# A decode step of a hybrid-attention kernel: value products placed ahead of the maxima and the gate tile, and the output weights' loads tied to the last value pages

## The chip, the core and the metric

The kernel runs on one core of a Trainium2 chip. The metric is device time in microseconds (us) from start to end of one execution; lower is better. The core's engines each follow a program of their own in order, and wait for one another through semaphores: TensorE (PE: matrix products), VectorE (DVE), ScalarE (ACT), GpSimd (POOL), and SyncE (SP), which here only issues transfers from memory (DMA). ACT and POOL issue transfers as well.

## What is computed

One layer of a decoder on 256 prompt tokens and on 8 decode sequences of 4 new tokens each, in float32. Two attentions run side by side on the same normalised input, and the part that matters here is the decode attention over cached pages:

```
h  = rmsnorm(x);  qa,ka,va, qd,kd,vd = split(h @ w_in)
oa = block-sparse attention   # decode: 4 blocks of 256 cached keys, the 3 with the highest q . mean(k) kept, + own keys
ob = differential attention   # softmax(q1 k1) - lam * softmax(q2 k2), then a norm per head
g  = sigmoid(h @ w_gate);  x = x + (ga * (oa @ w_out_a) + gb * (ob @ w_out_b)) @ w_out
x  = x + conv_ffn(rmsnorm(x));  y = rmsnorm(x)
```

Each decode sequence reads 8 pages of 128 rows from each of four caches (keys and values of either attention) by a page table: 4.19 MB of keys and 4.19 MB of values per sequence.

## The kernel before, in words

Every engine's order is written out by hand; nothing reorders it. After the input projections comes a loop of 8 steps, `b` = 0 to 7 (`LAST` = 7), one per decode sequence. It is a software pipeline: in step b the scores of sequence b+1 are made and turned into probabilities while the values of sequence b are multiplied. Two other jobs are threaded through it in pieces: the prompt's attention (`p_half(u)`, one piece of one head's scores, softmax and product) and the gate product `h @ w_gate` (`p_gate(m)`, one tile of 128 rows). In step b, u is 3 + 2b.

The pieces of a step, and their lines in the profile:

- `s_keys(b+1)` on TensorE, L654: the products of queries with the key pages. It waits until VectorE has transposed all 8 key pages (`s_turn_keys`, L1092, four pages at a time, in two places of a step).
- `s_stats` and `s_select` on VectorE (L1195 to L1219), with two small turns on TensorE (`s_stats`, L661 and L662): scores with bias, the block to drop, block maxima.
- `p_gate(u)` on TensorE: 8 matrix products, L516 with `hT`, into bank 7; ScalarE copies the tile out (`take_gate`, L882). Each gate tile waits for the copy of the one before.
- `s_maxima(b+1)` on TensorE (L666) brings the maxima back to all rows; `s_row_maxima` on VectorE (L1224 to L1228) forms the row maximum; `s_exp` on ScalarE (L905) takes the exponentials; `s_probs` on VectorE (L1236) turns them.
- `s_sums(b)` on TensorE (L673), and `s_values(b)` (L689, L692): the row sums, and the products with the value pages. The last one of these raises `v_used`, for which SyncE waits before it issues the 16 value pages of the next sequence (`load_v`, L383).
- `s_scale(b)` on VectorE (L1244 to L1248) divides by the row sums; it waits for `v_used`. `s_turn_out(b)` on TensorE (L698) and `s_take(b)` on VectorE (L1257 to L1260) bring the result into `oT`.

SyncE issues the key pages of sequence b+2 when `s_keys(b+1)` is done (`scored`, L378), so its queue alternates keys and values. ScalarE issues the gate weights after every second gate tile, and at the end of step 6 the attention output weights `w_out_a` and `w_out_b` (2 MB each, L803). After the loop TensorE multiplies `oT` by these two (L516 with `oT`).

On ScalarE a step reads, in this order and in both kernels:

```python
p_half(u)
p_gate(u)                      # take_gate: the copy of the gate tile
if b < LAST:
    s_exp(b + 1, 1 - e)        # waits for the row maxima
    shuffle(b + 1, 1 - e)
p_half(u + 1)
p_gate(u + 1)
```

Of the kernel before, what the change touches and what calls it, by code (L numbers as in the profile page):

```python
# [31 lines left out]
P = 128  # L32
# [3 lines left out]
DB, T = 8, 4  # L36
# [19 lines left out]
LAST = DB - 1  # L56
# [63 lines left out]
def first(i):  # L120

    return isinstance(i, int) and i == 0
# [29 lines left out]
def build(nc, a, out):  # L152
    with ExitStack() as ctx:
# [3 lines left out]
        def sem(name):  # L157
            return ctx.enter_context(nc.semaphore(name))
# [100 lines left out]
        v_in = [sem(f"v_in{s}") for s in range(2)]  # L259
# [64 lines left out]
        def slot4(s):  # L324
            return wbuf[:, s, :].rearrange("p (k n) -> p k n", k=4)

        def slot_gate(s):
            return wbuf[:, s, 0:2048].rearrange("p (k n) -> p k n", k=8)
# [173 lines left out]
        def _(pe):  # L502
# [9 lines left out]
            def tile(bank, weights, moving, opens=True, stop=True, after=None, signal=normed):  # L512
                for k, (w, x) in enumerate(zip(weights, moving)):
                    if after is not None:
                        pe.wait_ge(signal, after + k + 1)
                    last = mm(ps[:, bank, 0:TOK], w, x, start=(opens and k == 0),  # L516
                              stop=(stop and k == len(moving) - 1))
                return last
# [115 lines left out]
            def p_gate(m):  # L634

                if m == 0:
                    pe.wait_ge(q_copied, 2)
                if m < 16:
                    pe.wait_ge(w_in[m // 2 % 2], W_GATE + 16 * (m // 4 + 1))
                    pe.wait_ge(in_taken, 4 + T_GATE + m)  # L640
                    tile(7, [slot_gate(m // 2 % 2)[:, k, m % 2 * P:m % 2 * P + P] for k in range(DT)], h
                         ).then_inc(tile_ready, 1)

            def s_keys(b):

                if b >= 1:
                    pe.wait_ge(stats_ready, b)
                pe.wait_ge(z_ready, b * 8 + 8)
                pe.wait_ge(k_turned, b * NPG + NPG)
                for kind in range(2):  # L650
                    for m in range(4):
                        for q in range(4):
                            c0 = ZK * kind + 2 * ZH * q + 32 * m
                            last = mm(ps[32 * q:32 * q + 32, 0, HALF * kind:HALF * kind + HALF], Z[:, c0:c0 + 32],  # L654
                                      kblocks[:, :, kind, 4 * q + m, :], start=(m == 0), stop=(m == 3))
                last.then_inc(scored, 1)
# [12 lines left out]
            def s_sums(b, e):  # L669
                if not first(b):  # L670
                    pe.wait_ge(o_taken, b * 4)
                pe.wait_ge(s_exped, b * 2 + 2)
                mm(ps[:, 3, 400:402], con[:, C_SUMR:C_SUMR + P], rowsum[:, e], start=True, stop=True  # L673
                   ).then_inc(s_summed, 1)

            def s_values(b, e):

                def o(kind, par):
                    x = ROWS * (2 * kind + par)
                    return ps[x:x + ROWS, 2, :]  # L680

                pe.wait_ge(pt_act, b + 1)
                pe.wait_ge(pt_pool, (b + 1) * 8)
                for kind in range(2):
                    pe.wait_ge(v_in[kind], b * P + P)
                for g in range(0, NPG, 2):
                    for par in range(2):
                        for kind in range(2):
                            mm(o(kind, par), PT[:, e, kind, g + par, :], vals[:, kind, g + par, :], start=(g == 0),  # L689
                               stop=(par == 1 and g == NPG - 2))  # L690
                for kind in range(2):
                    last = mm(o(kind, 0), PT[:, e, kind, NPG, :], vnat[:, 2, kind, :], start=False, stop=True)  # L692
                last.then_inc(v_used, 1)
# [16 lines left out]
            for b in range(DB):  # L710
                u, e = 3 + 2 * b, b % 2
                if b < LAST:
                    s_keys(b + 1)
                p_half(u)
                if b < LAST:
                    s_stats(b + 1)
                p_gate(u)
                if b < LAST:
                    s_maxima(b + 1)
                s_sums(b, e)  # L720
                s_values(b, e)
                p_half(u + 1)
                s_turn_out(b)
                p_gate(u + 1)
# [74 lines left out]
        def _(act):  # L799
            fn, copy = nc.scalar.activation, nc.scalar.copy  # L800

            def load(s, dst, src):
                act.dma_start(dst, src).then_inc(w_in[s], 16)  # L803
# [129 lines left out]
            for b in range(DB):  # L933
                u, e = 3 + 2 * b, b % 2
                p_half(u)
                p_gate(u)
                if b < LAST:
                    s_exp(b + 1, 1 - e)
                    shuffle(b + 1, 1 - e)
                p_half(u + 1)  # L940
                p_gate(u + 1)
                if b == 6:
                    act.wait_ge(p_biased, 32)
                    load(0, slot4(0), w_oa_v)
                    load(1, slot4(1), w_ob_v)
            act.wait_ge(in_taken, 4 + T_OA)
# [80 lines left out]
        def _(dve):  # L1027
# [176 lines left out]
            def s_select(b):  # L1204

                dve.wait_ge(stats_turned, b + 1)
                vec_own.add(v.tensor_copy(allsum, ps[:, 1, 0:NBLK]))
                own(v.tensor_reduce(mx.rearrange("p (q r) -> p q r", q=4),
                                    ps[0:10, 1, P:2 * P].rearrange("p (q j r) -> p q r j", q=4, j=QUADS), AX.X, ALU.max))
                v.tensor_copy(mxb.rearrange("p (q j) r -> p q j r", q=4),  # L1210
                              mx.rearrange("p (q r) -> p q r", q=4).unsqueeze(2).broadcast_to([10, 4, QUADS, 8])
                              ).then_inc(max_ready, 1)
                own(v.tensor_reduce(low, allsum, AX.X, ALU.min))
                own(v.scalar_tensor_tensor(out=order, in0=allsum, scalar=low, in1=con[:, C_VEC + 3:C_VEC + 7],
                                           op0=ALU.is_equal, op1=ALU.mult))
                own(v.tensor_reduce(worst, order, AX.X, ALU.max))
                own(v.tensor_scalar(pen, order, worst, MASKED, ALU.is_equal, ALU.mult))
                s0 = S[:, 0, 0:HALF].rearrange("p (n i) -> p n i", n=NBLK)
                v.tensor_tensor(s0, s0, pen.unsqueeze(2).broadcast_to([P, NBLK, 64]), ALU.add).then_inc(m_ready, 1)  # L1219

            def s_row_maxima(b):

                dve.wait_ge(max_turned, b + 1)
                vec_own.add(v.tensor_copy(fmax.rearrange("p k n -> p (k n)"), ps[:, 1, 256:266]))  # L1224
                vec_own.wait(dve)
                own(v.tensor_tensor(fmax[:, 0, 0:NBLK], fmax[:, 0, 0:NBLK], pen, ALU.add))
                own(v.tensor_reduce(rowmax, fmax, AX.X, ALU.max))
                v.tensor_scalar(negmax, rowmax, -1.0, None, ALU.mult).then_inc(m_ready, 1)  # L1228
# [10 lines left out]
            def s_scale(b):  # L1239

                dve.wait_ge(s_summed, b + 1)
                for kind in range(2):
                    rows = slice(64 * kind, 64 * kind + 64)
                    vec_own.add(v.reciprocal(owt[rows, 0:1], ps[rows, 3, 400 + kind:401 + kind]))  # L1244
                vec_own.wait(dve)
                own(v.tensor_tensor(owt[:, 1:2], owt[:, 0:1], rweight, ALU.mult))
                dve.wait_ge(v_used, b + 1)
                v.tensor_scalar(On, ps[:, 2, :], owt[:, 1:2], None, ALU.mult).then_inc(on_ready, 1)  # L1248
# [27 lines left out]
            for b in range(DB):  # L1276
                u = 3 + 2 * b
                if b < LAST:
                    dve.wait_ge(scored, b + 2)
                    s_stats(b + 1)  # L1280
                p_half(u)
                if b < LAST:
                    s_select(b + 1)
                    s_row_maxima(b + 1)
                    s_probs(b + 1)
                if b + 2 < DB:
                    s_turn_keys(b + 2, range(0, 4))
                s_scale(b)
                p_half(u + 1)
                s_take(b)  # L1290
                if b + 2 < DB:
                    s_turn_keys(b + 2, range(4, 8))
                if b == LAST:
                    p_half(u + 2)
# [121 lines left out]
```

## Time and profile before

| what | before |
|---|---|
| time, median of 3 runs (lowest, highest) | 715.96 us (714.9, 716.22) |
| the profiled execution's own time | 715.37 us |
| its span, first to last instruction | 713.4 us |
| TensorE busy | 608.7 us (85%) |
| VectorE busy | 356.9 us (50%) |
| ScalarE busy | 221.6 us (31%) |
| mean granted TensorE clock | 0.929 of full |
| read from memory | 135.14 MB |

The profile is of one execution. Its own time is 2.0 us longer than its span (start and end of the program lie around it) and 0.6 us under the median. Busy shares are means over stages with different limits; the loop of decode steps that the change touches lies between 158 and 378 us of the span.

### The profile page before, as it was taken

To read this page: it belongs to the slowest core of one execution; us is meant where nothing else is said; L and a number is where in the kernel's file an instruction comes from. 1 tells how busy PE (TensorE), PEld (TensorE's weight loads), DVE (VectorE), ACT (ScalarE), POOL (GpSimd) and SP (SyncE) were. 2 spreads that over 40 slices of the span, in tenths; PEclk is the share of its full clock that TensorE was granted. 3 is DMA by queue.
4 is the path that set the end of the run, shared out by engine and by line. 5 is a ranking of instruction groups with operands and counts; after the bars stand their busy time and mean duration, and the time that the engine had idled before them with its cause. 6 is when DMAs were issued, how large, how long until landed. Compare 5 with 4: busy or idle time off the path is not lost.

```text
span 713.4 us, 10250 instructions
## 1 busy us (share of the span) xinstructions
PE 608.7 (85%) x3762; PEld 486.5 (68%) x3762; DVE 356.9 (50%) x760; ACT 221.6 (31%) x502; POOL 62.1 (9%) x168
## 2 busy tenths in 40 slices
PE   2559999879797878889539899599999998999994
PEld 1359999655555446556217677499999998777773
DVE  0373761475674767767305632657778785100004
ACT  1343342432121221221502002357566574000101
POOL 0050000612111121120100000300000000000000
PEclk9869999998899999898759999799999999999997
DMA  5778973996998988995651333616355452334401
GB/s 167 207 98 244 356 230 115 319 324 241 358 348 316 331 312 297 378 338 210 249 222 26 118 119 118 199 55 218 118 183 170 126 191 81 85 101 161 154 8 66
DMA packets 101416, 141.91 MB, mean 199 GB/s; under 512 B 13057, under 2 KB 58113, under 8 KB 101380
## 3 DMA queue, kind: packets, MB, share of 16 engines
q1 hardware_dynamic: 48308, 73.96, 31.9%
q10 hardware_dynamic: 51968, 63.97, 26.5%
q0 software_dynamic: 1104, 3.54, 1.4%
q8 instruction: 18, 0.29, 0.2%
q14 instruction: 18, 0.15, 0.1%
HBM read 135.14 MB, written 6.30 MB: 198 GB/s over the span
## 4 chain that ended last, share of the span: by engine, by line
PE 69%; DVE 18%; DMA 3%; ACT 3%; SPq 3%; issue 2%; ACTq 1%; POOL 0%; DVEq 0%; POOLq 0%
PE ps L516 25%; PE ps L537 11%; PE ps L539 10%; PE ps L538 10%; DVE arena_k L1092 7%; PE ps L654 5%; SPq L383 2%; PE ps L509 2%; PE ps L689 1%; DMA arena_v<-in_cache_diff_v 1%; DMA wbuf<-in_w_up 1%; DVE arena_s L1297 1%; DVE hT L1082 1%; PE ps L698 1%; ACT arena_s L905 1%
## 5 line engine op out<-in xcount | busy, mean ns | idle before, releaser
L537 PE MATMUL ps<-xhi,whi 128*128 128x288 f32 x352 | 106.1, 301 | 5.7 <-POOL xlo L443 5.7
L538 PE MATMUL ps<-xlo,whi 128*128 128x288 f32 x352 | 104.7, 298 | 0.0
L539 PE MATMUL ps<-xhi,wlo 128*128 128x288 f32 x352 | 104.4, 297 | 0.0
L516 PE MATMUL ps<-arena_q,wbuf 128*128 128x288 f32 x352 | 87.3, 412 | 3.4 <-DVEq L1375 3.4
L516 PEld LDWEIGHTS ps<-arena_q,wbuf 128*128 128x128 f32 x352 | 67.8, 193 | 22.6 <-DVEq L1375 3.6
L516 PE MATMUL ps<-hT,wbuf 128*128 128x288 f32 x256 | 76.0, 457 | 0.5 <-ACT arena_q L882 0.5
L1092 DVE STREAM_TRANSPOSE arena_k<-arena_k 128x1024 f32<-128x1024 f32 x64 | 74.3, 1211 | 3.2 <-DMA arena_k<-in_cache_diff_k 3.2
L537 PEld LDWEIGHTS ps<-xhi,whi 128*128 128x128 f32 x352 | 66.7, 189 | 7.2 <-issue 6.1
L537 PE MATMUL ps<-xhi,phi 128*128 128x288 f32 x192 | 58.0, 302 | 13.5 <-DVE plo L1097 13.5
L539 PEld LDWEIGHTS ps<-xhi,wlo 128*128 128x128 f32 x352 | 67.2, 191 | 0.0
L538 PEld LDWEIGHTS ps<-xlo,whi 128*128 128x128 f32 x352 | 67.0, 190 | 0.0
L516 PEld LDWEIGHTS ps<-hT,wbuf 128*128 128x128 f32 x256 | 54.4, 218 | 16.5 <-issue 0.7
L1319 DVE TENSOR_TENSOR wlo<-wbuf,whi 128x1024 fp32r<-128x1024 f32 x44 | 53.7, 1220 | 13.3 <-ACT whi L816 13.3
L538 PE MATMUL ps<-xlo,phi 128*128 128x288 f32 x192 | 57.7, 300 | 0.0
L539 PE MATMUL ps<-xhi,plo 128*128 128x288 f32 x192 | 57.4, 299 | 0.0
L816 ACT CAST whi<-wbuf 128x1024 fp32r<-128x1024 f32 x44 | 46.8, 1064 | 5.8 <-DMA wbuf<-in_w_up 5.8
L689 PE MATMUL ps<-arena_v,arena_s 128*32 128x512 f32 x256 | 31.5, 636 | 19.4 <-DMA arena_v<-in_cache_diff_v 19.4
L537 PEld LDWEIGHTS ps<-xhi,phi 128*128 128x128 f32 x192 | 37.0, 193 | 13.7 <-issue 13.7
L1378 DVE TENSOR_TENSOR xT<-xT,ps 128x288 f32<-128x288 f32 x8 | 3.6, 454 | 82.0 <-PE ps L516 82.0
L1097 DVE TENSOR_TENSOR plo<-wbuf,phi 128x1024 fp32r<-128x1024 f32 x24 | 30.2, 1264 | 26.0 <-ACT phi L841 26.0
L1347 DVE SCALAR_TENSOR_TENSOR arena_k<-arena_k,vnat 128x304 f32<-128x304 f32 x44 | 23.5, 534 | 33.0 <-ACT arena_k L992 32.1
L654 PE MATMUL ps<-arena_k,arena_s 128*32 128x256 f32 x512 | 32.2, 408 | 7.8 <-DVE arena_k L1092 7.8
(188 smaller groups left out, 860.0 us busy)
## 6 DMA issues: line engine op xcount, KB each, us to landing
wbuf<-in_w_up ACTq DMA_DIRECT2D x22, 1024.0 KB, 7.7
arena_k<-in_cache_moba_k SPq DMA_DIRECT2D x64, 256.0 KB, 5.2
arena_k<-in_cache_diff_k SPq DMA_DIRECT2D x64, 256.0 KB, 5.7
arena_v<-in_cache_moba_v SPq DMA_DIRECT2D x64, 256.0 KB, 4.8
arena_v<-in_cache_diff_v SPq DMA_DIRECT2D x64, 256.0 KB, 6.4
wbuf<-in_w_in ACTq DMA_DIRECT2D x6, 2048.0 KB, 11.8
wbuf<-in_w_down ACTq DMA_DIRECT2D x8, 1408.0 KB, 6.2
wbuf<-in_w_gate ACTq DMA_DIRECT2D x8, 1024.0 KB, 9.1
```

Of the source, the lines that this page charges most:

```text
L383: sp.dma_start(vals[:, kind, g, :], page(name, ids[g])).then_inc(v_in[kind], 16)
L516: last = mm(ps[:, bank, 0:TOK], w, x, start=(opens and k == 0), stop=(stop and k == len(moving) - 1))
L537: mm(ps[:, q, 0:TOK], high[:, q, k, :], xhi[:, k, :], start=(k == 0), stop=False)
L538: mm(ps[:, q, 0:TOK], high[:, q, k, :], xlo[:, k, :], start=False, stop=False)
L539: last = mm(ps[:, q, 0:TOK], low[:, q, k, :], xhi[:, k, :], start=False, stop=(k == DT - 1))
L654: last = mm(ps[32 * q:32 * q + 32, 0, HALF * kind:HALF * kind + HALF], Z[:, c0:c0 + 32], kblocks[:, :, kind, 4 * q + m, :], start=(m == 0) ...
L689: mm(o(kind, par), PT[:, e, kind, g + par, :], vals[:, kind, g + par, :], start=(g == 0), stop=(par == 1 and g == NPG - 2))
L816: copy(whi[:, q], up_weights(par, q)).then_inc(w_high, 1)
L1092: v.transpose(keys[:, g, :], keys[:, g, :]).then_inc(k_turned, 1)
L1097: v.tensor_tensor(plo[:, q], slot8(n % 2)[:, :, q * P:q * P + P], phi[:, q].bitcast(F32), ALU.subtract).then_inc(p_split, 1)
L1319: v.tensor_tensor(wlo[:, q], up_weights(par, q), whi[:, q].bitcast(F32), ALU.subtract).then_inc(w_split, 1)
L1347: vec_own.add(v.scalar_tensor_tensor(out=y, in0=e[:, 1:1 + CONV], scalar=taps[:, 17:18], in1=y, op0=ALU.mult, op1=ALU.add))
```

## The change

Three edits. On TensorE, in each step, `s_sums(b)` and `s_values(b)` come first after `s_stats(b+1)`, then the maxima, then the gate tile (before: gate tile, maxima, sums, values). On VectorE `s_scale(b)` moves from behind the first four key pages' transposes to a place ahead of `s_row_maxima(b+1)`. On ScalarE the loads of `w_out_a` and `w_out_b` move from the end of step 6 to the end of step 7 and wait until all pages of the second value cache have landed (`v_in[1]`). SyncE's and GpSimd's programs are the same.

```diff
--- before.py
+++ after.py
@@ -714,11 +714,11 @@
                 p_half(u)
                 if b < LAST:
                     s_stats(b + 1)
-                p_gate(u)
+                s_sums(b, e)
+                s_values(b, e)
                 if b < LAST:
                     s_maxima(b + 1)
-                s_sums(b, e)
-                s_values(b, e)
+                p_gate(u)
                 p_half(u + 1)
                 s_turn_out(b)
                 p_gate(u + 1)
@@ -939,8 +939,9 @@
                     shuffle(b + 1, 1 - e)
                 p_half(u + 1)
                 p_gate(u + 1)
-                if b == 6:
+                if b == LAST:
                     act.wait_ge(p_biased, 32)
+                    act.wait_ge(v_in[1], P * DB)
                     load(0, slot4(0), w_oa_v)
                     load(1, slot4(1), w_ob_v)
             act.wait_ge(in_taken, 4 + T_OA)
@@ -1281,11 +1282,12 @@
                 p_half(u)
                 if b < LAST:
                     s_select(b + 1)
+                s_scale(b)
+                if b < LAST:
                     s_row_maxima(b + 1)
                     s_probs(b + 1)
                 if b + 2 < DB:
                     s_turn_keys(b + 2, range(0, 4))
-                s_scale(b)
                 p_half(u + 1)
                 s_take(b)
                 if b + 2 < DB:
```

TensorE, from the key statistics of step 6 to the prompt's next scores; `stats,con` are the small turns, `hT,wbuf` the gate tile, `arena_v,arena_s` and `vnat,arena_s` the value products:

```order
 L662 MATMUL ps<-con,stats 10x128
-L516 MATMUL ps<-hT,wbuf 128x288 x8
-L666 MATMUL ps<-con,stats 128x10
-L673 MATMUL ps<-stats,con 128x2
-L689 MATMUL ps<-arena_v,arena_s 32x512 x16
-L692 MATMUL ps<-vnat,arena_s 32x512 x2
+L673 MATMUL ps<-stats,con 128x2
+L689 MATMUL ps<-arena_v,arena_s 32x512 x16
+L692 MATMUL ps<-vnat,arena_s 32x512 x2
+L666 MATMUL ps<-con,stats 128x10
+L516 MATMUL ps<-hT,wbuf 128x288 x8
```

The sums and the value products pass both the gate tile and the maxima, and the gate tile is now the last of the group; steps 0 to 5 read alike.

VectorE in a step before, from the end of `s_select` to the prompt's next piece (L1224 to L1228 are the row maxima, L1236 the turn of the probabilities, L1092 four key pages, L1244 to L1248 `s_scale`):

```order
L1219 TENSOR_TENSOR arena_s<-arena_s,stats 128x256
L1224 COPY stats<-ps 128x10
L1226 TENSOR_TENSOR stats<-stats 128x4
L1227 TENSOR_REDUCE stats<-stats 128x2
L1228 TENSOR_SCALAR stats<-stats 128x2
L1236 STREAM_TRANSPOSE arena_s<-arena_s 128x576
L1092 STREAM_TRANSPOSE arena_k<-arena_k 128x1024 x4
L1244 RECIPROCAL stats<-ps 64x1 x2
L1246 TENSOR_TENSOR stats<-stats,small 128x1
L1248 TENSOR_SCALAR arena_s<-ps,stats 128x512
L1132 ISA arena_s<-ps,wbuf 128x256
```

And the same place after, where every line number is one higher:

```order
L1220 TENSOR_TENSOR arena_s<-arena_s,stats 128x256
L1245 RECIPROCAL stats<-ps 64x1 x2
L1247 TENSOR_TENSOR stats<-stats,small 128x1
L1249 TENSOR_SCALAR arena_s<-ps,stats 128x512
L1225 COPY stats<-ps 128x10
L1227 TENSOR_TENSOR stats<-stats 128x4
L1228 TENSOR_REDUCE stats<-stats 128x2
L1229 TENSOR_SCALAR stats<-stats 128x2
L1237 STREAM_TRANSPOSE arena_s<-arena_s 128x576
L1093 STREAM_TRANSPOSE arena_k<-arena_k 128x1024 x4
L1133 ISA arena_s<-ps,wbuf 128x256
```

The three rows of `s_scale` stand ahead of the row maxima, and the prompt's piece follows the four transposes directly.

ScalarE at the end of step 6 and in step 7 (L916 are copies of the last `shuffle`, L878 the copy of the prompt's last turned probabilities):

```order
 L916 COPY arena_s<-arena_s 32x18x8
 L916 COPY arena_s<-arena_s 32x2x8x8 x3
+L878 COPY arena_s<-ps 128x384
 L803 DMA wbuf<-in_w_out_a 128x4x1024
 L803 DMA wbuf<-in_w_out_b 128x4x1024
-L878 COPY arena_s<-ps 128x384
```

The two loads come one copy later, and wait there for the value pages; the sigmoid of all gate tiles is the next work behind them in both kernels.

## Rows read from the trace of the kernel before

**Rows 1.** Chain of waits, 216 to 247 us: start us, us, what.
```profile
216.83 3.69 PE ps L654 x64
...
225.57 5.57 PE ps L516 x16
...
231.15 0.33 PE ps L666 x2
...
234.26 4.51 DVE arena_k L1092 x4
```

**Rows 2.** Timeline of TensorE, VectorE, ScalarE, 279 to 303 us: start, us, engine, line.
```profile
281.79 4.04 PE L516 MATMUL ps<-hT,wbuf 128*128 128x288 f32 x16
...
285.87 0.40 ACT L882 COPY arena_q<-ps 128x288 f32<-128x288 f32 x1 [2.29 <-PE ps L516]
...
286.99 0.54 ACT L905 ACTIVATE arena_s<-arena_s,stats 128x288 f32<-128x288 f32 x1 [0.72 <-DVE stats L1228]
...
293.37 0.32 DVE L1244 RECIPROCAL stats<-ps 64x1 f32<-64x1 f32 x2
...
294.59 0.41 DVE L1132 CUSTOM_DVE_ANT_0 arena_s<-ps,wbuf 128x256 f32<-128x256 f32 x1
...
297.44 4.62 DVE L1092 STREAM_TRANSPOSE arena_k<-arena_k 128x1024 f32<-128x1024 f32 x4
...
302.66 3.66 PE L654 MATMUL ps<-arena_k,arena_s 128*32 128x256 f32 x64
```

**Rows 3.** Busy time by stretch: us, PE, PEld, DVE, ACT, POOL, clock, DMA, GB/s.
```profile
217.00:247.00 30.00, 24.14 (x174) 15.17 (x170) 18.76 (x51) 7.03 (x24) 4.22 (x16) 0.94 0.91 320
...
345.00:368.00 23.00, 3.15 (x21) 2.35 (x25) 3.31 (x13) 6.49 (x7) 0.68 (x3) 0.58 0.97 365
```

**Rows 4.** Timeline, 236 to 354 us: page issues, TensorE's two waits, the sigmoid.
```profile
236.23 3.65 SPq L383 DMA_DIRECT2D arena_v<-in_cache_moba_v  x8
...
240.01 4.29 SPq L383 DMA_DIRECT2D arena_v<-in_cache_diff_v  x8
...
240.04 1.10 PE L698 MATMUL ps<-con,arena_s 128*128 128x64 f32 x8 [1.74 <-DVE arena_s L1248]
...
246.76 0.59 PE L654 MATMUL ps<-arena_k,arena_s 128*32 128x256 f32 x5 [1.68 <-DVE arena_k L1092]
...
349.35 4.23 ACT L948 ACTIVATE arena_q<-arena_q 128x1152 f32<-128x1152 f32 x3
```

**Rows 5.** Timeline of TensorE at 158 and 606 us, one stretch between.
```profile
158.33 6.58 PE L654 MATMUL ps<-arena_k,arena_s 128*32 128x256 f32 x64 [4.01 <-DVE arena_k L1092]
...
158.00:161.00 3.00, 2.67 (x28) 1.49 (x32) 0.18 (x1) 0.00 (x0) 0.00 (x0) 0.50 0.06 17
...
606.73 5.59 PE L516 MATMUL ps<-arena_q,wbuf 128*128 128x288 f32 x15 [3.37 <-DVEq L1375]
```

**Rows 6.** Chain of waits, 336 to 378 us.
```profile
340.20 0.31 PE ps L673 x2
...
340.51 3.57 PE ps L689 x32
...
344.09 0.87 PE ps L692 x4
...
358.02 9.51 DMA arena_v<-in_cache_diff_v
...
367.67 6.01 PE ps L689 x32
...
377.81 4.12 PE ps L516 x16
```

**Rows 7.** DMA issues by line: count, KB each, median us to landing.
```profile
wbuf<-in_w_in ACTq DMA_DIRECT2D x6, 2048.0 KB, 11.8
...
wbuf<-in_w_out_a ACTq DMA_DIRECT2D x1, 2048.0 KB, 8.7
...
arena_v<-in_cache_diff_v SPq DMA_DIRECT2D x64, 256.0 KB, 6.4
```

## What the change will do to the time

> **What bounds it now.** I read the chain of waits first, inside the loop of decode steps, because the change touches nothing else. In the step shown it runs from the key products to the prompt's piece, then through the whole gate tile on TensorE (5.57 us), the maxima behind it (0.33), the row maxima and exponentials, and the turned probabilities to the first four key pages' transposes (4.51) and on to the next key products [rows 1]. No transfer is in it. So the loop is set by a ring: key products, scores, probabilities, transposes, next key products. TensorE's value products are not on the ring, they lie beside VectorE's first transposes. That is the first thing to see: what the change moves forward on TensorE is work that costs nothing where it stands. The second thing is the tail. In the last stretch the DMA engines are at 0.97 of their time while TensorE has 3.15 us of work in 23 us [rows 3]: it waits for the last value pages, and the chain goes through their transfer until 367.53 [rows 6].
>
> **The moved products, one step.** I take the step from 279 to 303 us, whose gate tile ran at the full clock (4.04 us) [rows 2]. Before, the gate's copy on ScalarE ran from 285.87 to 286.27, and the exponentials followed at 286.99, when the row maxima were there [rows 2]. After, three things stand ahead of the gate tile: the sums (0.31), the value products (3.57 + 0.87 = 4.44) [rows 6] and the maxima (0.33) [rows 1], 5.08 together. ScalarE's program still has the gate's copy ahead of the exponentials, so they cannot start before 286.27 + 5.08 = 291.35. That is 4.36 later than 286.99. VectorE is ready long before: after the value products it has `s_scale` and the row maxima to do, some 2 us, beneath a gate tile of 4 us.
>
> What VectorE gets back is `s_scale`, which leaves the place behind the transposes: from 293.37 to 294.59, 1.22 us [rows 2]. Net, the ring grows by 4.36 - 1.22 = 3.14 us per step. Steps 0 to 5 carry this, 6 x 3.14 = 18.8. In steps 4 and 5 before, the second gate tile and not the transposes came last: the transposes ended at 297.44 + 4.62 = 302.06, the key products began at 302.66 [rows 2]. That 0.6 is slack which the growth uses up, so 1.2 comes off: **+17.6 us**. Step 6 belongs to the tail. The bounds of this term are narrow (16 to 19), since every part is a row.
>
> **TensorE's clock.** The longer ring has no more TensorE work in it, so TensorE stands idle longer, and all in one place, ahead of the key products. Before, it waited 1.74 us for `s_scale` in front of `s_turn_out`, and 1.68 us for the transposes in front of the key products [rows 4]. After, the first wait is gone (`s_scale` is long done), so TensorE finishes its second gate tile 1.74 earlier, and the transposes end 3.14 later: 1.68 + 1.74 + 3.14, some 6.6 us idle in each step. What follows an idle stretch of that size is in the trace. After 4.01 us of idle the key products took 6.58 us with the granted clock at 0.50, which is 1.2 GHz, where at 2.4 GHz they take 3.66 [rows 2, 5]: 2.92 lost. After 3.37 us of idle, 15 products took 5.59 us, where 15 sixteenths of the full-clock tile's 4.04 is 3.79 [rows 2, 5]: 1.80 lost. The key products are on the ring, so each such loss is paid. I take the mean, 2.4, for the six key products of steps 0 to 5: **+14.4 us**; bounds 0 (the clock stays up) and 6 x 2.92 = 17.5. Nearer the upper one, since the idle will be longer than either row's.
> The Trainium skill, TensorE: Matmul & The Clock Gate, section "Part 1: The HAM clock gate", speaks against so much: for modelling it puts the penalty of the ramp under 1% of a typical kernel's span. By that, an estimate from that page, the whole kernel would lose at most 7.2 us to it, and the sum below would be at most +11.3 instead of +18.5. It counts one ramp in a kernel; here I expect six.
>
> The low clock also falls on the ring before: the gate tile of rows 1 took 5.57, 1.5 above 4.04, and one other step reads alike. After, the value products stand at that place. I leave this term at nothing; if it vanishes it gives 3 back, and if the value products of steps 1 to 3 are caught at 6.01 instead of 3.57 [rows 6] it costs 7.
>
> **The tail.** In step 6 the value products begin with the sums' end at 340.51 before [rows 6]; with the gate tile (4.04) [rows 2] and the maxima (0.33) [rows 1] behind them they begin 4.4 us earlier. So the last value pages are asked for at 340.6 in place of 344.96, counted as if the steps ahead kept their length. Before, they took from 344.96 to 367.53, 22.6 us [rows 6], beside two weight loads of 2 MB. Alone they take less. Lower bound: 16 pages, 4.19 MB, at the 365 GB/s of the stretch [rows 3], 11.5 us. Upper bound: the same 16 pages in the loop, issued from 236.23 to 244.30 [rows 4] and the last landing 6.4 later [rows 7], 14.5 us, with key pages and a gate load queued before them. I take 13.5: 9.1 earlier. Together **-13.5 us**, bounds -12.5 and -15.5.
>
> The weights now start when the pages land. TensorE needs the first 10.14 us after that (367.67 to 377.81) [rows 6]; `w_out_a` took 8.7, and loads of that size 11.8 in a busier stretch [rows 7]. So nothing, or 1.7 at worst; the second load has another 14 us of products with the first ahead of it. The wait that is added stands in ScalarE's queue ahead of the sigmoid, which then runs after the landing; its main part of 4.23 us [rows 4] fits into the same 10.14.
>
> **Sum.** 17.6 + 14.4 - 13.5 = +18.5 us. Against the profiled execution's 715.37 that is 733.9; it lies 0.6 under the runs' median, so for the median I say **734.5 us**.
>
> **Rivals.**
> *The clock stays up, or drops only briefly, at the key products.* For: an idle wait of 1.68 us was followed by none [rows 4]. Against: both rows with over 3 us show it [rows 5]. With none of it, 715.96 + 17.6 - 13.5 = 720.1; with half (1.2 per step), 727.3. [...] Chance 0.17.
> *It gets worse:* the value products too run at the low clock in steps 1 to 3 (+7) and `w_out_a` is late (+1.7): 743. For: the gate tile in that place was caught [rows 1]. Against: of the three steps in which TensorE idles just ahead of that place, one escaped it before. Another way there would be value pages that have not landed when the products want them; but in the step shown the last page lands near 244.30 + 6.4 = 250.7, and the next step's products would want it about 8.7 us after 246.76 (as from 216.83 to 225.57) [rows 1, 4, 7]. Chance 0.08.
> *Faster: the pages set the length of a step.* The DMA engines are at 0.91 with 320 GB/s in a full step [rows 3]; if a late page and not the ring decided when the transposes run, the longer ring would hide behind the transfers, and only the tail's gain would be left: 715.96 - 13.5 = 702.5. It decides from the point where the ring's growth counts for less than 13.5 / 6 = 2.25 us per step. Against: the chain has no DMA piece in the step [rows 1]. Chance 0.05.
>
> **Numbers.** My forecast, with all six key products slowed and the tail shortened, has 0.70. The range 719.5 to 742 holds it, the first rival and part of the second. Within 0.2% (1.4 us, about what a measurement of this kernel can tell from no change) lies only the first rival's lower edge, if the 3 us come back as well: 0.03. Faster is the last rival, 0.05; slower 0.92.
>
> **What would show it.** In each step: the exponentials directly behind the gate's copy, not behind the row maxima; the value products before the gate tile; TensorE idle 6 to 7 us ahead of the key products, and these at 5 to 6.6 us with a granted clock of 0.50; a step of 33 to 36 us where it is 29.9 (216.83 to 246.76) [rows 1, 4]. At the end: value pages issued directly after step 6's products and landed within 12 to 15 us, TensorE's idle time there, now about 20 us (23 less 3.15) [rows 3], cut to about 6. Wrong would be: exponentials that start before the gate's copy, key products at 3.7 us throughout, or a wait for pages inside the loop.

## The result

The changed kernel takes 733.16 us (median of 4 runs, 731.85 to 734.03) where the kernel before takes 715.43 (4 runs beside it): a ratio of 1.0255, 95% interval 1.0218 to 1.0291. It is slower by 18 us. The profiled execution took 733.8 us, its span is 731.8.

The chain of waits in the step that answers to [rows 1]: start, us, engine, line.

```profile
224.10 5.08 PE ps L654 x64
...
233.79 0.50 PE ps L661 x2
...
234.74 4.79 PE ps L689 x32
...
239.53 0.85 PE ps L692 x4
...
240.38 0.32 PE ps L666 x2
...
240.70 4.09 PE ps L516 x16
...
244.81 0.40 ACT arena_q L882
...
245.72 0.71 ACT arena_s L905 x3
...
247.16 4.58 DVE arena_k L1093 x4
...
253.74 4.62 DVE arena_k L1093 x4
```

VectorE's lines are one higher than before. The value products (L689, L692) now stand on the chain, between the key statistics (L661) and the gate tile (L516). Behind the gate tile comes its copy on ScalarE (L882), and only then the exponentials (L905). In [rows 1] the chain went from the gate tile through the maxima to the exponentials, and no value product was on it.

That it is the copy and not the row maxima for which the exponentials wait is seen in a later step, which answers to [rows 2] (timeline: start, us, engine, line).

```profile
278.98 0.17 DVE L1229 TENSOR_SCALAR stats<-stats 128x2 f32<-128x2 f32 x1
...
282.04 0.40 ACT L882 COPY arena_q<-ps 128x288 f32<-128x288 f32 x1 [12.76 <-PE ps L516]
...
282.49 0.54 ACT L905 ACTIVATE arena_s<-arena_s,stats 128x288 f32<-128x288 f32 x1
...
296.18 4.45 PE L654 MATMUL ps<-arena_k,arena_s 128*32 128x256 f32 x37 [7.56 <-DVE arena_k L1093]
```

The row maxima are ready at 279.15. ScalarE gets the gate tile at 282.04 and starts the exponentials at 282.49, 3.3 us after they could have run.

The key products of the whole loop, by TensorE's timeline, answer to [rows 5]; the bracket is the idle time ahead of them.

```profile
159.26 5.03 PE L654 MATMUL ps<-arena_k,arena_s 128*32 128x256 f32 x64 [4.01 <-DVE arena_k L1093]
...
189.47 5.28 PE L654 MATMUL ps<-arena_k,arena_s 128*32 128x256 f32 x64 [6.60 <-DVE arena_k L1093]
...
224.10 5.04 PE L654 MATMUL ps<-arena_k,arena_s 128*32 128x256 f32 x64 [6.61 <-DVE arena_k L1093]
...
258.50 6.59 PE L654 MATMUL ps<-arena_k,arena_s 128*32 128x256 f32 x64 [6.64 <-DVE arena_k L1093]
...
296.18 6.53 PE L654 MATMUL ps<-arena_k,arena_s 128*32 128x256 f32 x64 [7.56 <-DVE arena_k L1093]
...
328.35 5.81 PE L654 MATMUL ps<-arena_k,arena_s 128*32 128x256 f32 x64 [7.69 <-DVE arena_k L1093]
...
359.67 5.51 PE L654 MATMUL ps<-arena_k,arena_s 128*32 128x256 f32 x64 [7.54 <-DVE arena_k L1093]
```

The idle time is 6.6 us in steps 0 to 2 and 7.5 to 7.7 in steps 3 to 5, where it was 1.68 in [rows 4], and each of these key products takes 5.0 to 6.6 us, where they took 3.66. The granted clock in such an idle stretch and behind it (us, PE, PEld, DVE, ACT, POOL, clock, DMA, GB/s):

```profile
251.90:258.50 6.60, 0.00 (x0) 0.03 (x1) 6.29 (x16) 1.65 (x6) 0.00 (x0) 0.68 0.76 267
...
258.50:262.00 3.50, 3.50 (x36) 1.88 (x40) 0.00 (x0) 0.00 (x0) 0.00 (x0) 0.50 0.02 5
```

TensorE does nothing for 6.6 us, and the key products behind that run at 0.50, which is 1.2 GHz.

The tail, by the timeline, answers to [rows 6] and [rows 7].

```profile
367.79 3.64 PE L689 MATMUL ps<-arena_v,arena_s 128*32 128x512 f32 x32
...
372.31 4.51 SPq L383 DMA_DIRECT2D arena_v<-in_cache_moba_v  x8
...
386.51 0.38 ACTq L803 DMA_DIRECT2D wbuf<-in_w_out_a  x1
...
386.57 5.71 PE L689 MATMUL ps<-arena_v,arena_s 128*32 128x512 f32 x32 [5.00 <-DMA arena_v<-in_cache_diff_v]
...
388.77 4.23 ACT L949 ACTIVATE arena_q<-arena_q 128x1152 f32<-128x1152 f32 x3
...
396.41 3.88 PE L516 MATMUL ps<-oT,wbuf 128*128 128x288 f32 x15 [1.26 <-DVE oT L1261]
```

The last value pages are asked for at 372.31, 0.9 us after the last wide value product has ended (its short partner L692 ends in between), and have landed by 386.5: 14.2 us, where it was 22.6. The weights' loads follow at 386.51, and the first product with them starts at 396.41.

Where the time went can be added up from three marks: the start of the loop's first key products, the end of its last ones, and the start of the first product with `w_out_a`. In the kernel before, the last key products stand at

```profile
329.86 3.63 PE ps L654 x64
```

and so end at 333.49.

| stretch | before | after | difference |
|---|---|---|---|
| up to the first key products of the loop | 158.33 | 159.26 | +0.9 |
| from there to the end of the last key products | 175.2 | 206.0 (159.26 to 365.2) | +30.8 |
| from there to the first product with `w_out_a` | 44.3 | 31.2 | -13.1 |
| the rest of the span | 335.6 | 335.4 | -0.2 |
| span | 713.4 | 731.8 | +18.4 |

### The profile page after: what moved, and what is told of

Read it like the earlier page. It is cut to its first block, busy times and chain, and to the rows that moved or that the text cites. A ratio compares the mean times of both kernels' runs of the same rounds, so it can differ in the third digit from the quotient of the medians.

```text
span 731.8 us, 10251 instructions
## 1 busy us (share of the span) xinstructions
PE 612.9 (84%) x3762; PEld 483.7 (66%) x3762; DVE 356.7 (49%) x760; ACT 220.8 (30%) x502; POOL 62.4 (9%) x168
## 4 chain that ended last, share of the span: by engine, by line
PE 70%; DVE 19%; ACT 3%; DMA 3%; issue 2%; SPq 2%; ACTq 1%; POOL 0%; DVEq 0%; POOLq 0%
PE ps L516 21%; PE ps L537 11%; PE ps L539 10%; PE ps L538 10%; DVE arena_k L1093 9%; PE ps L654 6%; PE ps L689 5%; PE ps L509 2%; DMA wbuf<-in_w_up 1%; DVE arena_s L1299 1%; SPq L383 1%; PE ps L692 1%; ACT arena_s L905 1%; DVE hT L1083 1%; DVE arena_s L1133 1%
## 5 line engine op out<-in xcount | busy, mean ns | idle before, releaser
L516 PE MATMUL ps<-arena_q,wbuf 128*128 128x288 f32 x352 | 87.3, 412 | 3.4 <-DVEq L1377 3.4
L516 PEld LDWEIGHTS ps<-arena_q,wbuf 128*128 128x128 f32 x352 | 67.9, 193 | 22.6 <-DVEq L1377 3.6
L654 PE MATMUL ps<-arena_k,arena_s 128*32 128x256 f32 x512 | 43.4, 513 | 46.6 <-DVE arena_k L1093 46.6
L537 PE MATMUL ps<-xhi,phi 128*128 128x288 f32 x192 | 58.1, 303 | 13.5 <-DVE plo L1098 13.5
L654 PEld LDWEIGHTS ps<-arena_k,arena_s 128*32 128x32 f32 x512 | 22.4, 146 | 67.2 <-issue 63.4
L516 PE MATMUL ps<-hT,wbuf 128*128 128x288 f32 x256 | 65.9, 411 | 0.5 <-ACT arena_q L882 0.5
L516 PEld LDWEIGHTS ps<-hT,wbuf 128*128 128x128 f32 x256 | 47.4, 190 | 12.7 <-issue 0.7
L537 PEld LDWEIGHTS ps<-xhi,phi 128*128 128x128 f32 x192 | 37.1, 193 | 13.7 <-issue 13.7
L1098 DVE TENSOR_TENSOR plo<-wbuf,phi 128x1024 fp32r<-128x1024 f32 x24 | 30.2, 1264 | 26.4 <-ACT phi L841 26.3
L869 ACT ACTIVATE arena_s<-arena_s 128x256 f32<-128x256 f32 x16 | 8.1, 508 | 111.5 <-DVE arena_s L1136 111.5
```

The source lines that it names most:

```text
L537: mm(ps[:, q, 0:TOK], high[:, q, k, :], xhi[:, k, :], start=(k == 0), stop=False)
L869: fn(pS[:, u % 4, 0:256], pS[:, u % 4, 0:256], ACT.Exp, bias=pstat[:, u, 2:3], accum_out=pstat[:, u, 4:5]).then_inc(p_exped, 1)
L1098: v.tensor_tensor(plo[:, q], slot8(n % 2)[:, :, q * P:q * P + P], phi[:, q].bitcast(F32), ALU.subtract).then_inc(p_split, 1)
```

## The experiments

My theory: steps 0 to 5 lose because the exponentials queue behind value products and gate copy, and because the idle time so made takes TensorE to its low clock; step 6 and the tail gain. Rivals: that the low clock plays a small part, that the pages or VectorE's moved `s_scale` make the loss, that the loads' place does not matter. Each kernel was timed beside the kernel before on the same chip; the ratio is what compares them, as the kernel before read 715.4 to 717.7 on these occasions.

| kernel | median us | ratio to before (95%) |
|---|---|---|
| the change | 733.16 | 1.0255 (1.0218 to 1.0291) |
| 1 late weights alone | 707.94 | 0.9886 (0.9853 to 0.9919) |
| 2 order alone | 737.55 | 1.0305 (1.0274 to 1.0336) |
| 3 order in step 6 alone, late weights | 703.34 | 0.9833 (0.9810 to 0.9856) |
| 4 change, exponentials ahead of the copy | 715.39 | 0.9993 (0.9973 to 1.0013) |
| 5 change, idle ahead of key products filled | 725.10 | 1.0095 (1.0072 to 1.0119) |
| 6 change, `s_scale` put back | 733.30 | 1.0207 (1.0171 to 1.0242) |
| 7 as 3, maxima and exponentials first | 705.03 | 0.9823 (0.9791 to 0.9856) |
| 8 as 7, idle filled | 691.08 | 0.9643 (0.9615 to 0.9671) |
| 9 as 3, idle filled | 700.80 | 0.9779 (0.9751 to 0.9807) |
| 10 as 5, second idle place filled | 714.90 | 0.9995 (0.9981 to 1.0009) |

**1. Late weights alone.** The kernel before with the third edit only:

```diff
-                if b == 6:
+                if b == LAST:
                     act.wait_ge(p_biased, 32)
+                    act.wait_ge(v_in[1], P * DB)
```

> The kernel before with only the third edit: the two output weights are asked for when the last value pages have landed; TensorE and VectorE keep their old order. My theory: the pages then land some 14 us after step 6's products instead of 22.6, nothing else changes, and the time falls by 8 to 9 us to about 707. Rival (the last pages are slow by themselves, or the weights then come too late for TensorE): 713 to 717.

Measured 707.94, ratio 0.9886. The timeline of its tail:

```profile
346.41 3.66 SPq L383 DMA_DIRECT2D arena_v<-in_cache_moba_v  x8
...
360.10 0.37 ACTq L803 DMA_DIRECT2D wbuf<-in_w_out_a  x1
...
360.16 5.45 PE L689 MATMUL ps<-arena_v,arena_s 128*32 128x512 f32 x32 [10.49 <-DMA arena_v<-in_cache_diff_v]
```

The pages take from 346.41 to 360.1, 13.7 us. This edit is a gain by itself, of the size expected.

**2. Order alone.** The change with the loads back where they were:

```diff
-                if b == LAST:
+                if b == 6:
                     act.wait_ge(p_biased, 32)
-                    act.wait_ge(v_in[1], P * DB)
```

> The changed kernel with the loads of the two output weights put back to the end of step 6; TensorE and VectorE as changed. My theory: the loop stays as long as in the changed kernel, the last pages take 22 to 23 us again beside the weights, and the time is 740 to 743. Rival (the loads' place does not matter): 733.

Measured 737.55, ratio 1.0305: half a per cent above the change. The intervals of the two overlap a little, though each of its runs (736.45 and up) is slower than each of the change (734.03 and down). The time lies 2.5 us under the range expected and 4.5 over the rival's (no difference). The reason is in the timeline.

```profile
372.57 4.28 SPq L383 DMA_DIRECT2D arena_v<-in_cache_moba_v  x8
...
380.19 0.37 ACTq L803 DMA_DIRECT2D wbuf<-in_w_out_a  x1
...
390.96 4.49 PE L689 MATMUL ps<-arena_v,arena_s 128*32 128x512 f32 x24 [9.13 <-DMA arena_v<-in_cache_diff_v]
```

The pages take from 372.57 to 390.9, 18.3 us, not 22 to 23. In the kernel before the pages were asked for at 344.97, and the first of the two loads at

```profile
343.98 0.38 ACTq L803 DMA_DIRECT2D wbuf<-in_w_out_a  x1
```

So with the changed order ScalarE reaches the two loads 7.6 us after the pages were asked for, and not 1 us ahead of them, and I take it that only the later pages share the DMA engines with the weights. In these kernels the price of the loads depends on how far behind the pages they come.

**3. Order in step 6 alone.** Late weights, and in TensorE's loop:

```diff
+                if b == LAST - 1:
+                    s_sums(b, e)
+                    s_values(b, e)
+                    s_maxima(b + 1)
+                    p_gate(u)
+                else:
...
```

> The kernel before with the third edit, and with the value products ahead of maxima and gate tile in step 6 alone; steps 0 to 5 and VectorE as before. My theory: the loss of the change lies in steps 0 to 5 and its whole gain behind step 6's key products, so this has the gain (13 us) without the loss: about 702.5, and the key products stay at 3.7 us. Rival (moving the products costs in step 6 as well, or the pages need their 22 us): 707 to 716.

Measured 703.34, ratio 0.9833. A gain of 12 us, nearly all of the 13 expected, is there without the loss, so the loss lies in steps 0 to 5. It is faster than both kernels, and than the first experiment by half a per cent.

**4. Exponentials ahead of the gate's copy.** The change, and on ScalarE:

```diff
                 p_half(u)
+                if b < LAST:
+                    s_exp(b + 1, 1 - e)
                 p_gate(u)
                 if b < LAST:
-                    s_exp(b + 1, 1 - e)
                     shuffle(b + 1, 1 - e)
```

> The changed kernel, but ScalarE takes the exponentials ahead of the gate tile's copy. My theory says that the ring grows because the exponentials queue behind that copy: without it they start after value products, s_scale's last operation and row maxima, about 3 us earlier in each of steps 0 to 5, so the time falls by 18 us or more to 705 to 716, with less idle time ahead of the key products. Rival (the value products' place alone, or VectorE's moved s_scale, makes the loss, and ScalarE's order does not matter): 731 to 735.

Measured 715.39, ratio 0.9993. One step of its timeline, and the last key products of the loop:

```profile
268.32 3.69 PEld L516 LDWEIGHTS ps<-hT,wbuf 128*128 128x128 f32 x16
...
269.66 0.54 ACT L905 ACTIVATE arena_s<-arena_s,stats 128x288 f32<-128x288 f32 x1 [9.87 <-DVE stats L1230]
...
272.51 0.40 ACT L882 COPY arena_q<-ps 128x288 f32<-128x288 f32 x1 [1.70 <-PE ps L516]
...
339.88 5.35 PE L654 MATMUL ps<-arena_k,arena_s 128*32 128x256 f32 x64 [4.41 <-DVE arena_k L1094]
```

The exponentials run at 269.66, beneath the gate tile (268.32 to 272.47), and the copy follows at 272.51. Three lines on ScalarE give back 18 us, which is the upper end of the times expected. They don't undo the whole loss of the loop: from the first key products (159.79) to the end of the last (345.2) it takes 185.4 us, 20.6 less than in the change but 10.2 more than before, and the gain in the tail covers that. The key products stay slow (33.9 us for six, where six at 3.66 would be 22.0), since 3.3 to 4.4 us of idle time remain ahead of them.

**5. Idle time filled.** The change, with products that are never read, after the second gate tile of steps 0 to 5:

```diff
                 p_gate(u + 1)
+                if b < LAST - 1:
+                    for n in range(14):
+                        mm(ps[:, 6, 256:512], ident, hT[:, n % DT, 0:256], start=True, stop=True)
```

> The changed kernel with 14 added products (128x256, into an unused part of a bank, results never read) after the second gate tile of steps 0 to 5, some 6 us of TensorE work in the 6.6 to 7.7 us for which it idles there. My theory: the key products of these steps are slow only because of the idle time ahead of them; with it filled they take 3.7 us instead of 5.1 to 6.6, six times 2.2 us, and the time falls by 13 us to about 720, or to 716 if the value products keep the full clock too. Rival (the key products are slow for another reason, such as transfers into the same memory): 733 or more.

Measured 725.10 beside 717.70, ratio 1.0095. TensorE's timeline in one step:

```profile
225.87 3.66 PE L654 MATMUL ps<-arena_k,arena_s 128*32 128x256 f32 x64 [0.56 <-DVE arena_k L1096]
...
233.30 1.12 PE L619 MATMUL ps<-arena_s,vnat 128*64 128x256 f32 x2 [2.46 <-DVE oT L1159]
...
235.75 5.52 PE L689 MATMUL ps<-arena_v,arena_s 128*32 128x512 f32 x32
```

The key products take 3.66 us with the same transfers beside them, so the idle time made them slow. The gain, 1.6% or 11 us, is smaller than 13 because the low clock lasted longer at its second place in the step: behind the 2.46 us for which TensorE waits in the prompt's piece, the value products took 5.5 us here (granted clock 0.50 where they start), 4.8 in the change.

**6. `s_scale` put back.** The change, with `s_scale(b)` on VectorE behind the first four transposes again, as before:

```diff
-                s_scale(b)
                 if b < LAST:
                     s_row_maxima(b + 1)
                     s_probs(b + 1)
                 if b + 2 < DB:
                     s_turn_keys(b + 2, range(0, 4))
+                s_scale(b)
```

> The changed kernel with s_scale back behind the first four transposes on VectorE, TensorE and ScalarE as changed. By the sum of rows alone the ring grows by 1.2 us more per step, 7 in all: 740. By the clock as I have it, TensorE then idles ahead of the turned output and not ahead of the key products: the second gate tile is slow (6 us) and overhangs the transposes by about 1 us, and the key products take 3.7 us again, which gives back most of it: 730 to 737. Rival (s_scale's move was a loss of its own): under 730.

Measured 733.30 beside 717.70, ratio 1.0207, so not slower than the change though a step of the ring is 1.2 us longer. TensorE's timeline:

```profile
220.70 1.97 PE L698 MATMUL ps<-con,arena_s 128*128 128x64 f32 x8 [6.09 <-DVE arena_s L1249]
...
222.46 5.78 PE L516 MATMUL ps<-hT,wbuf 128*128 128x288 f32 x16
...
228.17 3.66 PE L654 MATMUL ps<-arena_k,arena_s 128*32 128x256 f32 x64
```

The idle time, 6.1 us, now stands ahead of the turned output; that takes 1.97 us instead of 1.10 and the second gate tile 5.8 instead of 4.1, and the key products run at the full clock. The gate tile runs beside the transposes and ends 1 us after them in step 0, and within 0.2 us of them in steps 1 to 5, so most of what it loses costs nothing. As the clock theory has it: where the idle time falls decides who pays for it.

**7. Maxima and exponentials first.** The third kernel, with the exponentials ahead of the copy as in the fourth, and on TensorE in steps 0 to 5:

```diff
-                    p_gate(u)
                     if b < LAST:
                         s_maxima(b + 1)
+                    p_gate(u)
                     s_sums(b, e)
```

> The kernel of the third experiment (value products ahead in step 6 only, late weights), and in steps 0 to 5 the maxima ahead of the gate tile on TensorE and the exponentials ahead of the gate tile's copy on ScalarE; value products stay behind the gate tile. If the ring is what sets the loop, each step loses VectorE's wait for the gate tile, 1.1 to 4 us in the trace of before: 690 to 697. Rival (TensorE's second gate tile or the pages then set the step): 699 to 703.

Measured 705.03 beside 717.70, ratio 0.9823: within the interval the third kernel's time (0.9833), which the rival had said, and not the gain that I expected. The rival's reasons, the second gate tile or the pages, are not what the chain of waits shows in one step:

```profile
226.79 0.23 DVE stats L1218
...
227.06 0.60 PE ps L666 x2
...
227.65 7.12 PE ps L516 x16
...
241.42 1.05 PE ps L698 x8
```

TensorE waits for VectorE's block maxima (L1218), and the gate tile behind that wait takes 7.12 us. Value products, prompt's piece and turned output come behind it on the chain: the chain now stays on TensorE there, and the low clock took what had been won.

**8. The same, idle time filled.** Five added products in the middle of the prompt's piece in steps 1 to 3, and 2 or 4 ahead of the maxima:

```diff
+            def fill(n, m):
+                pe.wait_ge(in_taken, 4 + T_GATE + m)
+                for k in range(n):
+                    mm(ps[:, 7, 0:256], ident, hT[:, k % DT, 0:256], start=True, stop=True)
...
                 if u - 2 in RESULT:
                     p_turn(RESULT.index(u - 2))
+                if u in (5, 7, 9):
+                    fill(5, u)
...
                     if b < LAST:
+                        fill(2 if b in (1, 2, 3) else 4, u)
                         s_maxima(b + 1)
```

The added products write to the gate's bank, which the next gate tile overwrites; nobody reads them.

> The seventh kernel with TensorE's waits in steps 0 to 5 filled with added products (128x256 into the gate's bank, overwritten by the next gate tile, never read): 5 in the middle of the prompt's piece in the steps where it waits 2.5 us there, and 2 to 4 ahead of the maxima. In the seventh kernel the gate tile behind those waits took 5.6 to 7.2 us in each of these steps, where it takes 4.0 at the full clock. My theory: it does so only because of the idle time ahead of it, so the filled kernel gets back most of 12 us on a chain that now runs through TensorE: 692 to 698. Rival (the low clock has another cause, or the ring sets the step again as soon as TensorE is shorter): 702 to 706.

Measured 691.08, ratio 0.9643, a little better than expected. The same place of its chain:

```profile
221.98 0.32 PE ps L673 x2
...
222.29 4.08 PE ps L516 x16
...
226.49 3.57 PE ps L696 x32
```

The gate tile takes 4.08. By the ratios, added work that nobody reads saves 13 us.

**9. The third kernel, idle time filled.** The same five products, and 3 ahead of the turned output:

```diff
                 p_half(u + 1)
+                if b < LAST - 1:
+                    fill(3, u + 1)
                 s_turn_out(b)
```

> The third kernel with the same fill: 5 products in the prompt's piece where TensorE waits 2.5 us, and 3 ahead of the turned output. There the gate tile on the ring is slow in one or two steps only (5.9 us in one of them, 4.0 in the next) and the second gate tile sets two steps by some 0.6 us. My theory: 2 to 4 us less than the third kernel, 699 to 701.5. Rival: no difference, 702.5 to 704.

Measured 700.80, ratio 0.9779 (the third: 0.9833). In the range expected; the two intervals just fail to overlap.

**10. The change, both idle places filled.** The fifth kernel, and in the prompt's piece the five products of the eighth:

```diff
+                if u in (5, 7, 9):
+                    fill(5, u)
```

> The fifth kernel (the changed kernel, idle time ahead of the key products filled) with 5 more added products in the prompt's piece of steps 1 to 3, where TensorE waits 2.5 us ahead of the value products. In the fifth kernel these still took 5.3 to 5.7 us where 3.6 is the full clock. My theory: with both places filled key and value products keep the full clock, and what is left of the loss is the order alone: the prediction's 17.6 less 13.5, 1.004 to 1.007 of the kernel before (719 to 721 at its median of 716). Rival (the growth by order is of another size, or the value products are slow for another reason): 1.009 or more, or below 1.002.

Measured 714.90, ratio 0.9995 (0.9981 to 1.0009): below what I expected, on the rival's low side. The timeline of TensorE and ScalarE:

```profile
221.40 3.66 PE L661 MATMUL ps<-arena_k,arena_s 128*32 128x256 f32 x64 [0.55 <-DVE arena_k L1103]
...
230.19 3.64 PE L696 MATMUL ps<-arena_v,arena_s 128*32 128x512 f32 x32
...
284.84 3.66 PE L661 MATMUL ps<-arena_k,arena_s 128*32 128x256 f32 x64 [1.50 <-DVE arena_k L1103]
...
300.48 0.54 ACT L915 ACTIVATE arena_s<-arena_s,stats 128x288 f32<-128x288 f32 x1
...
343.32 3.66 PE L661 MATMUL ps<-arena_k,arena_s 128*32 128x256 f32 x64 [1.50 <-DVE arena_k L1103]
```

The key products of steps 1 to 6 and the value products of steps 0 to 6 are at the full clock. The loop from the first key products (159.60) to the end of the last (343.32 + 3.66) is 187.4 us, 12.2 longer than before and 18.6 shorter than in the change. In step 4 the exponentials (L915) start 15.64 us behind the key products. Before, it was 11.26, from

```profile
275.73 3.66 PE L654 MATMUL ps<-arena_k,arena_s 128*32 128x256 f32 x64 [0.46 <-DVE arena_k L1092]
```

to the 286.99 of [rows 2].

## Why the prediction was right

The time was forecast at 734.5 and measured at 733.16, by the mechanism that was given. That the sum came so near is in part luck: the order's term came out 1.1 us lower and the clock's 1.5 lower, and the first key products were 1.55 faster; against that stand +1.3 from the term left at nothing, 1.6 of small pieces, 0.9 at the start and 0.4 less gain in the tail.

- **The ring.** The exponentials run behind the gate's copy, as said, and the fourth experiment shows that this order is the cause: without it the loop is 20.6 us shorter, about six times the 3.3 us for which the exponentials waited. The term was +17.6. The tenth kernel measures it alone: its loop is 12.2 us longer than before. But before had low-clock time in its own loop, which the tenth does not: 2.9 us in two gate tiles (5.07 and 5.57 on the chain, where 3.88 is the full clock) and 1.4 in the first key products (6.58 against 5.23). Together 16.5. With the same low-clock time taken off, the exponentials come 4.2 to 4.4 us later in a step than before, and 3.9 in step 1, where I said 4.36. From there to the next key products the step is 1.2 us shorter in steps 0 to 3, where I said 1.22, and 2.0 and 2.2 in steps 4 and 5, where I said 1.82. So about half of the 1.1 left over is the second gate tile of steps 4 and 5, which before had held the key products up by 0.8 and 0.9 us and not by 0.6.
- **The idle time and the clock.** 6.6 us of idle were forecast, 6.60 to 6.64 stand in steps 0 to 2 and about 1 more in steps 3 to 5. The term was +14.4; the six key products add up to 35.0 us where six at 3.69 would be 22.1: 12.9. My reason for leaning to the upper bound, that more idle time costs more, is not borne out: the key products took 6.58 behind 4.01 us of idle time before, 5.04 and 6.59 behind 6.6 us, and 5.51 to 6.53 behind 7.5 to 7.7. Why they differ stays open. The fifth and sixth experiments show that the idle time is the cause. So the rival with the clock up was wrong: from the tenth kernel to the change the low clock costs 18.4 us of span (713.4 to 731.8), 2.5%. The Trainium skill, TensorE: Matmul & The Clock Gate, section "Part 1: The HAM clock gate", puts the penalty of the ramp at under 1% of a typical kernel's span. For one ramp the trace agrees: the 2.5% are paid in six steps, some 0.4% in each, so the figure does not limit a kernel that pays it in every step.
- **The term left at nothing.** The value products of steps 1 to 3 were caught (5.02, 4.79 and 5.11 by the chain against 3.57: 4.2), and the 2.9 at the gate tiles vanished: +1.3, inside the bounds of -3 and +7. About 1.6 us of the loop's 30.8 I have not put down to single lines; the prompt's small products in the same slow stretches are the likely place. The first key products, 1.55 us faster than before, and the start, 0.9 later, stand ahead of the first moved instruction; the profiles of the other kernels read 4.9 to 6.6 us for these key products.
- **The tail.** Forecast -13.5, measured -13.1: value products earlier by 4.4 (2.6 us after the last key products instead of 7.0), pages in 14.2 us where I took 13.5. `w_out_a` landed 7.3 us after its issue (the issues' median in the profile after) and was not waited for; the sigmoid (388.77, 4.23 us) fits, as said. The first and third experiments give the tail alone, 8 us for the loads and 12 with the order.
- **The rivals.** Pages that set the step's length: wrong, the chain has no transfer in the loop. The worse case: half of it came (value products), the late `w_out_a` did not.
- **The sign given for a step.** I said 33 to 36 us. From key products to key products the steps 0 to 5 took 30.2, 34.6, 34.4, 37.7, 32.2 and 31.3: I had worked it out from one step, and before they already differed, 26.9 to 29.9.

In the experiments the second, seventh and tenth expectations were off, and the fifth and eighth by about 1 to 2 us. The second missed because the pages' slowing by the weights depends on their issue times, the seventh because I had not counted the low clock at the gate tile, which by then was on the chain. In the tenth I subtracted the tail from the order's term and forgot the low-clock time that before itself loses and the tenth does not, which I had named in the prediction as "gives 3 back".

## What to carry to other kernels

Work that lies beside the chain costs nothing where it stands; moved ahead of the chain's own work it costs time (here 4.4 us in a step, less 1.2 won elsewhere), and each in-order queue behind it must be looked through: here the exponentials waited for a copy that they have nothing to do with, and one swap on ScalarE took the 18 us back. That only made the change as fast as the kernel before; the third experiment, which leaves steps 0 to 5 alone, is 12 us better still. A longer chain also makes idle time on TensorE, and here what followed it paid at 1.2 GHz: ask what stands first behind the wait, and if it is on the chain, move the wait or fill it. An edit that helps one step of a loop (value products ahead in step 6, with the pages waiting for them) need not be made in all.

## What the runs showed that was not expected

- Filling idle time with products that nobody reads is worth a lot: the seventh kernel went from 0.9823 to 0.9643 with it, the change from 1.0255 to 0.9995.
- Filled in one place, the low clock lasted longer in the next: with the 6.6 us ahead of the key products filled, the value products behind a wait of 2.46 us rose from 4.8 to 5.5 us in the same step. A wait that short is not always followed by it: in the kernel before, the gate tile behind such a wait (2.45 to 2.7 us) took 5.28 and 5.73 us in steps 1 and 2 and 4.04 in step 3, and in the ninth kernel the key products behind 2.15 us took 5.35 twice and 3.66 once. What decides is not shown.
- The last value pages took 22.6 us with the two weight loads issued 1 us ahead of them, 18.3 with the loads 7.6 us behind, and 13.7 and 14.2 (first experiment, the change) with the loads after they had landed.
